# Split products by token: 512 columns per multiplication in two open banks, the weight split divided by contraction blocks

## The edit

A step `vd` or `xv` no longer makes half of the columns over the whole contraction, but all 512 columns over half of the contraction (four blocks of 128), for both token tiles, each tile in a bank of its own. The first step of a pair opens both banks, the second closes them. So a step has 4 x 3 x 2 = 24 multiplications of 512 columns. The weight split of such a step covers four blocks of 512 columns in place of eight blocks of 256. VectorE's copy of either bank waits for the second step of the pair; its place in the list stays as it was. The first step waits for both banks to be free. What waited for one half of `vd` now waits for both.

```diff
@@ -58,6 +58,11 @@
     if kind == "xq":
         return step[2] > 0
     return kind in ("qd", "kd", "vd", "xv", "sc_c", "sc_h", "sc_b")
+
+
+def by_rows(step):
+
+    return step[0] in ("vd", "xv")
 
 
 def x_split(source, l):
@@ -490,11 +493,20 @@
         ex_pe, ex_act, ex_dve = sem("ex_pe"), sem("ex_act"), sem("ex_dve")
         of = [{n: sem(f"of{l}_{n}") for n in ("slots", "pe", "act", "dve", "shift", "end")} for l in range(DEPTH)]
 
-        def split_cols(step):
+        def split_part(step):
 
             n = slot_reader[step][-1]
+            w, low = wide(ring[:, n % RING, :]), wide(ring_low[n % RING][:])
+            if by_rows(step):
+                k = slice(step[-1] * (KD // 2), (step[-1] + 1) * (KD // 2))
+                return n, w[:, k, :], low[:, k, :]
             c = step[-1] % 2 * T
-            return n, wide(ring[:, n % RING, :])[:, :, c:c + T], wide(ring_low[n % RING][:])[:, :, c:c + T]
+            return n, w[:, :, c:c + T], low[:, :, c:c + T]
+
+        def high_part(step):
+
+            v = split[:, (2 + split_no[step] % 2) * KD * T:(3 + split_no[step] % 2) * KD * T]
+            return v.rearrange("p (k n) -> p k n", n=BANK if by_rows(step) else T)
 
         def x_source(source):
             return memT if source == "mem" else hT
@@ -796,10 +808,10 @@
                 elif kind == "w_split":
 
                     pool.wait_ge(*at(ACT, step))
-                    n, w, low = split_cols(step[1])
+                    n, w, low = split_part(step[1])
                     k = slice(KD // 2, KD)
                     done(nc.gpsimd.tensor_tensor(low[:, k, :], w[:, k, :],
-                                                 w_high[split_no[step[1]] % 2][:, k, :].bitcast(F32), ALU.subtract))
+                                                 high_part(step[1])[:, k, :].bitcast(F32), ALU.subtract))
                 elif kind == "blk":
                     _, k, t = step
 
@@ -1052,7 +1064,7 @@
                             act.wait_ge(*at(PE, split_steps[i - 2]))
                         if step[1][0] == "sc_c":
                             act.wait_ge(ex_pe, n_pe(0, "G", PAIRS - 1))
-                        done(nc.scalar.activation(w_high[i % 2], w, ACTF.Copy))
+                        done(nc.scalar.activation(high_part(step[1]), w, ACTF.Copy))
                     elif kind == "xk":
                         _, l, m = step
                         done(nc.scalar.activation(xkT[:, 2 * m:2 * m + 2, :], psum(step).rearrange("p (a b) -> p a b", a=2),
@@ -1255,7 +1267,7 @@
                         continue
                     kind = step[0]
                     if PE in takes(step):
-                        dve.wait_ge(*at(PE, step))
+                        dve.wait_ge(*at(PE, (*step[:-1], 1) if by_rows(step) else step))
                     if kind == "levels":
                         dve.wait_ge(*at(POOL, ("masks",)))
                         part = step[1]
@@ -1382,8 +1394,7 @@
                         dve.wait_ge(*at(DVE, prev))
                         done(V.tensor_tensor(m[:, t], m[:, t], psum(step).rearrange("p (a b) -> p a b", a=NH), ALU.subtract))
                     elif kind == "vd":
-                        c0 = step[1] * T
-                        done(V.tensor_copy(vd[:, :, c0:c0 + T], psum(step).rearrange("p (a b) -> p a b", a=NT)))
+                        done(V.tensor_copy(vd[:, step[1], :], psum(step)))
                     elif kind == "d_scores":
                         _, hd = step
                         b = hd % 2
@@ -1480,14 +1491,12 @@
                         done(V.tensor_tensor(x_low[:, k, :], x_source(source)[:, k, :], x_high[:, k, :].bitcast(F32), ALU.subtract))
                     elif kind == "w_split":
                         dve.wait_ge(*at(ACT, step))
-                        i = split_no[step[1]]
-                        n, w, low = split_cols(step[1])
-                        k = slice(0, KD // 2 if POOL in takes(step) else KD)
-                        done(V.tensor_tensor(low[:, k, :], w[:, k, :], w_high[i % 2][:, k, :].bitcast(F32), ALU.subtract))
+                        n, w, low = split_part(step[1])
+                        k = slice(0, KD // 2 if POOL in takes(step) else w.shape[1])
+                        done(V.tensor_tensor(low[:, k, :], w[:, k, :], high_part(step[1])[:, k, :].bitcast(F32), ALU.subtract))
                     elif kind == "xv":
-                        _, l, half, c = step
-                        c0 = half * BANK + c * T
-                        done(V.tensor_copy(xv[:, :, c0:c0 + T], psum(step).rearrange("p (a b) -> p a b", a=NT)))
+                        _, l, half, t = step
+                        done(V.tensor_copy(xv[:, t, half * BANK:(half + 1) * BANK], psum(step)))
                     elif kind == "xs":
                         _, l, hd = step
                         if hd >= 2:
@@ -1644,7 +1653,7 @@
                           "sc_b": ("sc", 0)}.get(kind, ("x", 0))
                 for g in range(2):
                     pe.wait_ge(*at(DVE, ("x_split", *source, g)))
-                return w_high[split_no[step] % 2], split_cols(step)[2]
+                return high_part(step), split_part(step)[2]
 
             def by_feature_split(step):
 
@@ -1661,13 +1670,15 @@
             def by_token_split(step):
 
                 high, low = split_parts(step)
-                b = ps[:, bank_of[step], :]
+                part = step[-1]
                 for t in range(NT):
+                    b = ps[:, bank_of[(*step[:-1], t)], :]
                     c = slice(t * P, (t + 1) * P)
-                    ins = chain(b[:, t * T:(t + 1) * T],
-                                [pair for k in range(KD) for pair in (
-                                    (x_high[:, k, c], low[:, k, :]), (x_high[:, k, c], high[:, k, :]),
-                                    (x_low[:, k, c], high[:, k, :]))])
+                    for i in range(KD // 2):
+                        k = part * (KD // 2) + i
+                        M(b, x_high[:, k, c], low[:, i, :], start=k == 0, stop=False)
+                        M(b, x_high[:, k, c], high[:, i, :], start=False, stop=False)
+                        ins = M(b, x_low[:, k, c], high[:, i, :], start=False, stop=k == KD - 1)
                 done(ins)
 
             def by_token(step, src, t):
@@ -1856,6 +1867,10 @@
                                      }.get(bank, (ex_dve, n * DVE_ALL)))
                     elif prev is not None:
                         pe.wait_ge(*at(empties(prev), prev))
+                    if by_rows(step) and step[-1] == 0:
+
+                        other = before[(*step[:-1], 1)]
+                        pe.wait_ge(*at(empties(other), other))
                     if kind == "params":
                         pe.wait_ge(rows_in, 64)
                         rows = TAPS * 12 + STAPS * KD
@@ -1989,8 +2004,9 @@
                         for j in range(2):
                             hd = 2 * hp + j
                             pe.wait_ge(*at(ACT, ("d_pT", hd)))
-                            if hp == 0:
-                                pe.wait_ge(*at(DVE, ("vd", j)))
+                            if hp == 0 and j == 0:
+                                for t in range(NT):
+                                    pe.wait_ge(*at(DVE, ("vd", t)))
                             r = slice(j * AH, (j + 1) * AH)
                             M(b[r, 0:T], vd[:, 0, hd * AH:(hd + 1) * AH], dpT[j][:, 0:T], start=True, stop=False)
                             ins = M(b[r, P:T], vd[:, 1, hd * AH:(hd + 1) * AH], dpT[j][:, T:T + P], start=False, stop=True)
```

More of the change, by code:

```diff
@@ L461, in trunk_kernel @@
         odd_up = carve(KD * BANK, at=at_odd - KD * BANK)
-        x_high, x_low, w_high0, w_high1 = (
-            split[:, i * KD * T:(i + 1) * KD * T].rearrange("p (k t) -> p k t", k=KD) for i in range(4))
-        w_high = [w_high0, w_high1]
+        x_high, x_low = (split[:, i * KD * T:(i + 1) * KD * T].rearrange("p (k t) -> p k t", k=KD) for i in range(2))
         gidx = sb("gidx", [P, NT, G])
```

## What the kernel has to compute

```python
D_MODEL, SEQ, DEPTH, N_MEM, DN_WIDTH, DA_WIDTH, XA_HEADS = 1024, 256, 2, 256, 512, 512, 4
...
def mixer_ab(x, w_in, conv_w, a_log, dt_bias, norm_w, w_out):
    ...
    qkv, z, beta_in, a_in, qkv_d = jnp.split(x @ w_in, [3 * DN_WIDTH, 4 * DN_WIDTH, 4 * DN_WIDTH + DN_HEADS, 4 * DN_WIDTH + 2 * DN_HEADS], axis=-1)
    ...
    o = gated_delta_rule_chunked(q, k, v, g, beta).transpose(0, 2, 1, 3)
    ...
    qd, kd, vd = (t.astype(f32).reshape(b, s, DA_HEADS, DA_HEAD_DIM).transpose(0, 2, 1, 3) for t in jnp.split(qkv_d, 3, -1))
    o_b = dilated_attention(qd, kd, vd).transpose(0, 2, 1, 3).reshape(b, s, DA_WIDTH)
    return jnp.concatenate([o_a, o_b], -1).astype(x.dtype) @ w_out

def memory_cross_attention(x, mem, w_q, w_kv, w_o):
    b, s, d = x.shape
    q = (x @ w_q).astype(jnp.float32).reshape(b, s, XA_HEADS, XA_HEAD_DIM)
    k, v = (t.astype(jnp.float32).reshape(b, -1, XA_HEADS, XA_HEAD_DIM) for t in jnp.split(mem @ w_kv, 2, -1))
    p = jax.nn.softmax(jnp.einsum('bshd,bmhd->bhsm', q, k) * (XA_HEAD_DIM ** -0.5), axis=-1)
    o = jnp.einsum('bhsm,bmhd->bshd', p, v).reshape(b, s, d).astype(x.dtype)
    return o @ w_o
...
def reference(x, mem, ...):
    h = x
    for layer in range(DEPTH):
        i = layer // 2
        if layer % 2 == 0:
            y = mixer_ab(h, ...)
        else:
            y = short_conv_mixer(h, sc_w_in[i], sc_conv_w[i], sc_w_out[i])
        h = layer_norm(DEEPNORM_ALPHA * h + y, ln_g[layer, 0], ln_b[layer, 0])
        y = memory_cross_attention(h, mem, xa_w_q[layer], xa_w_kv[layer], xa_w_o[layer])
        h = layer_norm(DEEPNORM_ALPHA * h + y, ln_g[layer, 1], ln_b[layer, 1])
        y = grouped_moe(h, router_w, router_b, moe_w_gate[layer], moe_w_up[layer], moe_w_down[layer])
        h = layer_norm(DEEPNORM_ALPHA * h + y, ln_g[layer, 2], ln_b[layer, 2])
    return h
```

## Baseline

| what | before |
|---|---|
| time, median of 3 (lowest to highest) | 1084.98 us (1083.8 to 1087.44) |
| profiled execution, span | 1083.1 us |
| PE busy | 1009.0 us (93%) |
| DVE busy | 417.0 us (39%) |
| ACT busy | 257.4 us (24%) |
| chain that ended last: PE, DMA, DVE | 77%, 9%, 8% |
| DMA | 281.00 MB, mean 259 GB/s |

### Its profile

One profiled execution on the slowest core, in us unless ns is written; L12 is line 12 of the kernel. 1 busy time (PEld: TensorE's weight loads), 2 busy tenths in 40 slices (PEclk: granted clock), 3 DMA queues, 4 the chain that ended last, 5 costly groups with the idle time before them and its releaser, 6 DMA issues.

```text
span 1083.1 us, 14189 instructions
## 1 busy us (share of the span) xinstructions
PE 1009.0 (93%) x5684; PEld 660.0 (61%) x5684; DVE 417.0 (39%) x779; ACT 257.4 (24%) x423; POOL 104.1 (10%) x78
## 2 busy tenths in 40 slices
PE   6999999999999999999989899999976999999984
PEld 5999885699857444443344799589734444444431
DVE  2866663655325222112113676464244122222114
ACT  3544346234301211111111433124201111111100
POOL 4400310120003000000000400040021000000000
PEclk9999999999999999999999999999997999999998
DMA  9946003443619999999999656237392999999991
GB/s 298 370 141 211 1 2 117 156 156 117 233 35 386 370 337 387 387 387 387 387 387 386 238 197 231 78 116 273 125 340 79 361 342 386 387 387 387 387 383 43
DMA packets 140505, 281.00 MB, mean 259 GB/s; under 512 B 4812, under 2 KB 7044, under 8 KB 140452
## 3 DMA queue, kind: packets, MB, share of 16 engines
q1 hardware_dynamic: 138112, 273.72, 69.8%
q10 hardware_dynamic: 2244, 6.38, 1.5%
q0 software_dynamic: 96, 0.14, 0.2%
HBM read 279.18 MB, written 1.05 MB: 259 GB/s over the span
## 4 chain that ended last, share of the span: by engine, by line
PE 77%; DMA 9%; DVE 8%; issue 3%; ACT 3%; POOL 0%; DVEq 0%; POOLq 0%; SPq 0%; ACTq 0%
PE ps L1615 36%; PE ps L1708 18%; PE ps L1716 8%; DMA ring<-in_moe_w_up 7%; PE ps L1728 5%; PE ps L1621 3%; PE ps L2018 2%; DVE ring_low L1486 2%; PE ps L2005 2%; PE ps L1626 2%; DMA ring<-in_ab_w_in 1%; ACT split L1055 1%; ACT arena L870 1%; DVE hn L1465 1%; DVE arena L1162 1%
## 5 line engine op out<-in xcount | busy, mean ns | idle before, releaser
L1615 PE MATMUL ps<-split 128*128 128x256 f32 x1312 | 240.4, 286 | 7.2 <-DVE split L1480 3.3
L1615 PEld LDWEIGHTS ps<-split 128*128 128x128 f32 x1312 | 205.8, 193 | 9.8 <-issue 4.9
L1708 PE MATMUL ps<-ring,hT 128*64 128x512 f32 x640 | 168.1, 593 | 0.3
L1615 PE MATMUL ps<-split,ring_low 128*128 128x256 f32 x496 | 141.2, 285 | 0.0
L1716 PE MATMUL ps<-ring,arena 128*64 128x512 f32 x512 | 114.3, 596 | 14.6 <-ACT arena L870 7.3
L1180 DVE TENSOR_TENSOR arena<-arena,ps 128x512 f32<-128x512 f32 x16 | 11.0, 688 | 301.8 <-PE ps L1708 301.8
L1486 DVE TENSOR_TENSOR ring_low<-ring,split 128x2048 fp32r<-128x2048 f32 (+1 forms) x41 | 96.8, 2366 | 59.1 <-ACT split L1055 59.1
L1708 PE MATMUL ps<-arena,hT 128*64 128x512 f32 x384 | 111.6, 592 | 0.5 <-DMA ring<-in_moe_w_up 0.5
L1708 PEld LDWEIGHTS ps<-ring,hT 128*64 128x64 f32 x640 | 54.6, 137 | 72.3 <-issue 70.0
L1615 PEld LDWEIGHTS ps<-split,ring_low 128*128 128x128 f32 x496 | 95.8, 193 | 0.0
L1055 ACT ACTIVATE split<-ring 128x2048 fp32r<-128x2048 f32 x41 | 77.9, 1908 | 67.6 <-PE ps L1615 55.0
(11 more groups left out here) (265 smaller groups left out, 1058.9 us busy)
## 6 DMA issues: line engine op xcount, KB each, us to landing
ring<-in_moe_w_down SPq DMA_DIRECT2D x64, 1024.0 KB, 14.0
ring<-in_moe_w_up SPq DMA_DIRECT2D x24, 2048.0 KB, 15.8
ring<-in_moe_w_gate SPq DMA_DIRECT2D x32, 1024.0 KB, 14.1
arena<-in_moe_w_gate SPq DMA_DIRECT2D x32, 1024.0 KB, 14.3
ring<-in_xa_w_kv SPq DMA_DIRECT2D x8, 2048.0 KB, 9.1
arena<-in_moe_w_up SPq DMA_DIRECT2D x8, 2048.0 KB, 17.5
ring<-in_ab_w_in SPq DMA_DIRECT2D x6, 2048.0 KB, 18.6
ring<-in_sc_w_in SPq DMA_DIRECT2D x6, 2048.0 KB, 19.5
```

The source lines that it names most:

```text
L1615: ins = M(dst, a, b, start=i == 0, stop=i == len(pairs) - 1)
L1708: ins = M(b[r, :], xgT[:, k, r], w[j][:, k, :], start=k == 0, stop=k == KD - 1)
```

## Timing with the edit

The edit cost 2.3% of the run time.

The changed kernel takes 1109.78 us (median of 4 runs, 1108.94 to 1111.48) against 1084.6 us before (the median with one more run beside it); the ratio is 1.0231, with a 95% interval of 1.021 to 1.0253. The loss is 25 us, twice the 12.5 us that were forecast.

A forecast was written before the change was run, and what follows sets the result against it. TensorE was taken to set the pace where the change acts. Waits of 18.6 us, about 1 us of it already there, less 5 us saved, left 12.5 us added: 1097 us, range 1088 to 1106 us.

The forecast's parts named there:

- the 12.5 us that were forecast: Whole kernel: 18.6 us of waits added, about 1 us already there, 5 us saved; 12.5 us remain; slower 0.86.
- 5.6 us after `vd`: Behind vd's second half: copy, subtraction and hand-over, 3.5 us, plus position masks, 2.1 us, keep TensorE waiting 5.6 us.
- 3.5 us in the middle of each `xv` group: Mid xv group: copy of 0.69 us, subtraction of 2.3 us and about 0.5 us hand-over follow the second half.
- 3.6 and 2.4 us at the ends: End of each xv group: hT evictions queue behind the same wait, 3.6 us in layer 0, about 2.4 us in layer 1.
- nothing later hides it: After the new waits: loads follow the release of their slots and shift with the work, so nothing later should hide this.
- The saving was put at 5 us: Ten vd and xv steps: half the instructions saves only their fixed part, about 0.5 us each, 5 us in all.
- The strongest way to the other side: VectorE's waits are covered by the order of steps, only the saving is left, near 1080 us; faster given 0.09.

## Review

### Why the prediction was right in its direction and wrong in its size

The main cause of the 25 us is the place of VectorE's copies in its order of work. Both banks of a pair are complete only with its second half, but the first copy kept its place ahead of the next weight subtraction, so the subtraction, which used to run under a product, now starts after it. With both copies moved behind that subtraction and everything else of the change kept, the kernel took 1082.56 us. With only the later wait of these copies put into the kernel before, its narrow products kept, it took 1109.83 us. So the wait alone makes the loss, by its length and by the clock that falls behind it, and the new form of the products adds nothing to it.

**Right: where the new waits arise, and how long they are.** The prediction let each copy, subtraction and eviction run on VectorE one after the other behind the second half of the product. It had 5.6 us after `vd`, 3.5 us in the middle of each `xv` group, and 3.6 and 2.4 us at the ends, 18.6 us in all. The trace of the changed kernel shows TensorE idle for 5.19 us after `vd`, 3.45 and 4.11 us in the middle of the groups and 3.53 and 2.25 us at the ends, 18.5 us in all. That sum could be made from the durations of a copy, a subtraction and the evictions because VectorE runs its list in order.

**Right: nothing later hides it.** The prediction held that weight loads start when their slots come free and so shift with the work. From the first attention scores of layer 1 to the end of the profiled execution it is 333.8 us before (1083.1 - 749.31) and 332.8 us after (1107.2 - 774.42). The stretch between the groups, from the first attention scores of layer 0 to the last layer norm before the `xv` group of layer 1, took 440.15 us before (272.25 to 712.40) and 441.82 us after (288.87 to 730.69). It hides nothing either; the granted clock was 0.75 from 610 to 620 us there in the changed kernel, and no run shows whether the change has to do with that.

**Wrong: a wait was priced at its own length alone.** The prediction added up the lengths of the waits, 18.6 us, and had no term for the pace of TensorE behind them. This is the main missing part of the sum. After four of the five waits TensorE came back at half clock: three products of 256 columns took 0.64 us in place of 0.36 us, and the granted clock was 0.50 over the 6 us behind the wait after `vd`, where it was 1.00 before. With multiplications of a constant in the four longest waits, so that TensorE hardly stood idle in them, the kernel took 1102.22 us in place of 1109.78 us, 7.6 us less. Of this, 0.8 us is useful work that began sooner; the rest goes with the clock, which stayed at 1.00 behind these waits. This fill left one drop to 0.57 over 4 us behind an unfilled wait, another 4 x (1 - 0.57) = 1.7 us. The stretches of the changed kernel behind its waits, each length times the share of the clock that is missing, give about the same: 6 x 0.50 after `vd`, 4 x (0.31 + 0.50 + 0.12) in layer 0 and 4 x (0.50 + 0.13) in layer 1 are 9.2 us. The Trainium skill, "TensorE: Matmul & The Clock Gate", Part 1, says that the throttled state is the default and that activity releases it; the trace agrees, with 1.2 GHz after idleness and 2.4 GHz when the same work follows a filled wait.

**Wrong: the saving was put at 5 us.** The prediction took a multiplication of 512 columns as half of a plain float32 record of 0.44 us, so 0.22 us and 5.25 us for a step, 0.5 us less than before. In the changed kernel the first two steps run from 73.87 to 84.32 us in 46 starts, 0.227 us each, so 5.45 us for 24 of them against 5.76 us before: 0.3 us in each of ten steps, 3 us. With the copies moved and the waits gone the whole kernel gained 2.1 us by the medians (ratio 0.998, 0.9965 to 0.9995). The reasoning was right that as many columns pass and only the fixed part of an instruction is saved. 256 more columns cost 0.227 - 0.120 = 0.107 us, so of the 120 ns of a product of 256 columns 13 ns are fixed, and 240 multiplications fewer save 3 us.

The ledger: 18.5 us of waits, less 0.9 us of waiting that was there before, less 3 us saved, make 14.6 us. With the 9.2 us of clock from the stretches it is 23.8 us, where the two profiled executions differ by 24.1 us (1107.2 - 1083.1) and the medians by 25.2 us. It is no finer than a few microseconds: the clock also differed where the change does nothing, 0.79 from 66 to 74 us before and 1.00 from 66 to 73 us after.

The strongest way to the other side was that the order of steps covers the copies after all, so that only the saving is left, with about 1080 us. It needed another order of VectorE's work than the list gives; the variant that had such an order took 1082.56 us.

### What to carry to other kernels

When an accumulation is cut by contraction in place of by columns, its results all come at the end: look up every consumer in the orders of the other engines, and move its place in the list together with the wait, or it will hold up the work behind it that feeds the next product. Price an idle gap of TensorE at its length plus the slow stretch after it; here 18.5 us of gaps cost some 9 us more in clock. Doubling the columns of a multiplication saves only its fixed part, here about 13 ns of 120 ns; it brought 2 us in all once no wait came with it.

### What the runs showed of the hardware that was not expected

- A wait of a given length does not always cost the clock. At the end of the group of layer 1, a wait of 2.25 us was followed by a clock of 1.00 in the changed kernel, and one of 2.26 us by 0.57 over 4 us in the kernel with its other four waits filled. The other four waits of the changed kernel (5.19, 3.45, 3.53 and 4.11 us) were each followed by a low clock (0.50, 0.69, 0.50 and 0.50 over the next 4 to 6 us).
- Filling the wait was enough to keep the clock: after 5.07 us of multiplications that nobody uses, the products ran at 0.12 us each from the start, and after 5.19 us of idleness at 0.21 us each for about 6 us.
- A product of 512 columns with a rounded operand starts every 0.227 us at full clock and one of 256 columns every 0.120 us, so 256 columns more cost 0.107 us, which is 256 columns at 2.4 GHz.
